# Attention output as (P x) W_V in place of P (x W_V), with x also loaded token by token, cached K pages read in the X phase, and the first two units multiplied in turn

## The chip, the cores and the metric

The program runs on all 8 cores of one Trainium2 chip. Each core owns 64 of the 512 prompt tokens and one of the 8 sample sequences, reads all the weights for itself, and exchanges nothing with the others. The metric is the device time in microseconds (us) of the slowest core; lower is better.

## The reference, cut to what matters

One decoder layer in float32. Only the parts that the change touches are written out.

```python
u = rmsnorm(x, g_mix)                       # 2048 features; prompt 512 tokens, sample 1 token per sequence
q, k, v, z, xbc, dt = split(u @ w_in)       # q, k, v, z: 1024 columns each; xbc: 1536; dt: 16
# prompt: 8 heads, two softmax maps per head, causal, ALiBi
w = softmax(s[0]) - lam * softmax(s[1])     # [queries, keys] per head
o = w @ v                                   # v = u @ w_v, 128 columns per head
# sample: the same over 2048 cached keys (16 pages of 128 rows) and the new one
o_s = w[:p] @ v_past + w[p:] @ v_new
# outputs also hold k and v of every token
h = h + concat(attn_norm(o), ssm(...)) @ w_out
h = h + square(relu(rmsnorm(h) @ w_up)) @ w_down
y = final(h + ple_gate(...))
```

## The kernel before

The work is cut into 206 **units**, each a 1 MiB piece of a weight matrix: 128 rows x 2048 floats. A table, `ORDER`, lists the steps; `UNITS` lists the units in the order in which they are loaded. For every unit four things happen:

- SyncE's queue loads it into a slot `raw` of a ring (L502) after waiting, on `unit_done`, for the unit that held the slot before;
- ScalarE copies it, rounded, into a slot `wh` (L523);
- VectorE writes the remainder, `raw - wh`, over the raw slot as `wl` (L806);
- TensorE multiplies `wh` by both halves of the activations and `wl` by their high half, so every float32 product becomes three passes.

There are two parts. The **first part**, 44 units, makes q, k, v, z, x/B/C and dt. "Full" units (kinds X, B, K, V) are the stationary operand, one 128x128 block at a time, and the normed input `uhl` of all 516 columns (512 token positions and the sample's, padded) moves past, as two halves of 258 columns: 96 matmuls a unit, of which `full_hi` issues 64 (L1345) and `full_lo` 32 (L1362). "Owned" units (Q, Z, C) are needed for the core's own 65 tokens alone: there the 65 columns of `uhl` are stationary and the weights move, 512 columns at a time, in 12 matmuls (L1387 and L1391). The order is X0, two units of Q, X1, two of Q, ... X7, two of Z; then C, B; then K0 to K7; then V0 to V7. In this part four raw slots and three wh slots serve all units, because `uhl` (16 tiles of input) and the raw input take the rest of the memory.

Around these units, `side(s)` on each engine issues the rest after step `s`: the causal convolution of each X and B tile on VectorE (L901, L908), with ScalarE's bias and sigmoid; the state-space mixer in the K steps; the sample's attention over 16 gathered K pages in steps `S_K+7` to `S_K+14` (GpSimd multiplies even pages and VectorE odd ones, L1279 and L1019, and VectorE reduces them all, L1020); the prompt's softmax, one head in every second step of the V steps; the transposes of V (L1597) and the product `P V` (L1587); and 16 gathered V pages, weighted and summed on VectorE and GpSimd (L1081, L1292, L1073).

The **second part**, 162 units (PLE, OUT, UP, DN, GT), has only owned units, as 12 matmuls of 512 columns each. By then the memory of `uhl` is free and the ring has ten raw slots; a unit of this part can be loaded only when its slot is, and the slots inside `uhl` come free while the last V unit is multiplied.

Engines run their own programs in order. The queue of SyncE is one too: a load that waits for a slot holds back all later ones.

## Time and profile before

| | |
|---|---|
| median of 3 runs | 972.87 us (971.99 to 973.91) |
| the profiled execution's own time | 977.11 us |
| its span on the slowest core | 975.6 us (all cores: 968.9 to 975.6) |
| mean granted clock of TensorE | 0.979 to 0.985 of 2.4 GHz |
| busy: TensorE, VectorE, ScalarE, GpSimd | 93%, 73%, 52%, 13% of the span |
| bytes moved | 242.3 MB, mean 248 GB/s |
| chain that ended last | TensorE 54%, DMA 24%, VectorE 8% |

The span is what the profiler sees between a core's first and last instruction. The profiled execution took 977.11 us, 1.5 us more than its span, and 0.4% more than the median of the runs. A busy share is a mean over two parts with different limits, so the views by stretch tell more than the shares.

### The profile page before, as it was taken

Reading aid. Unit: us, or ns where it says so; the run is one execution under the profiler, and the core shown is the slowest. Engines: PE = TensorE matmul, PEld = TensorE weight load, DVE = VectorE, ACT = ScalarE, POOL = GpSimd, SP = SyncE. Lnnn points to the kernel's source line nnn. Section 1 sums busy time; section 2 is a strip of 40 time slices with the busy share of each in tenths; the row PEclk is TensorE's granted clock in tenths of the full one; section 3 lists DMA queues with packets and bytes.
Section 4 is the critical chain, followed back from the end, with each engine's and each line's share of the span. In section 5 each row is a group of like instructions: output and inputs, shape, how many; then the busy total and the mean of one; then the engine's idle time right before and its main releaser. Section 6 shows DMA issues by size and latency. Waiting matters only on the chain.

```text
span 975.6 us, 14626 instructions; the slowest of 8 cores (968.9 to 975.6 us)
## 1 busy us (share of the span) xinstructions
PE 910.7 (93%) x5329; PEld 668.0 (68%) x5329; DVE 712.9 (73%) x628; ACT 510.2 (52%) x450; POOL 126.8 (13%) x111
## 2 busy tenths in 40 slices
PE   4979999999999979998999999999999999999995
PEld 4859898899799979998655556555554544544453
DVE  5657655566458965787599998888777777777785
ACT  5644543434121223322677777777665666666673
POOL 0021010123226720542000030000000000000000
PEclk9979999999999989999899999999999999999998
DMA  8664564535456645669799999999999999999990
GB/s 263 217 171 130 178 210 132 173 113 85 87 173 216 207 139 91 196 198 309 223 318 338 341 340 336 337 341 338 336 338 339 341 335 335 343 338 342 330 330 30
DMA packets 42309, 242.30 MB, mean 248 GB/s; under 512 B 9216, under 2 KB 9728, under 8 KB 16128
## 3 DMA queue, kind: packets, MB, share of 16 engines
q1 hardware_dynamic: 31392, 220.46, 69.0%
q0 software_dynamic: 4608, 16.78, 5.4%
q10 hardware_dynamic: 6240, 4.13, 2.0%
q8 instruction: 44, 0.72, 0.3%
q14 instruction: 25, 0.20, 0.1%
HBM read 239.19 MB, written 2.17 MB: 247 GB/s over the span
## 4 chain that ended last, share of the span: by engine, by line
PE 54%; DMA 24%; DVE 8%; issue 7%; ACT 4%; POOL 1%; SPq 1%; ACTq 0%; DVEq 0%; POOLq 0%
DMA raw<-in_w 22%; PE ps L1387 16%; PE ps L1345 15%; PE ps L1391 9%; PE ps L1362 7%; DVE wl L806 3%; ACT wh L523 3%; DMA xt<-in_x 1%; DMA page<-in_cache_k,pidx 1%; PE ps L1438 1%; PE ps L1587 1%; PE ps L1618 1%; PE ps L1608 1%; DVE vsum L1081 1%; PE ps L1677 1%
## 5 line engine op out<-in xcount | busy, mean ns | idle before, releaser
L806 DVE TENSOR_TENSOR wl<-raw,wh 128x2048 fp32r<-128x2048 f32 (+1 forms) x208 | 479.8, 2314 | 128.9 <-ACT wh L523 127.7
L523 ACT ACTIVATE wh<-raw 128x2048 fp32r<-128x2048 f32 (+1 forms) x208 | 391.8, 1895 | 126.8 <-DMA raw<-in_w 115.2
L1345 PE MATMUL ps<-uhl,wh 128*128 128x258 f32 x1600 | 211.6, 293 | 25.6 <-ACT wh L523 20.8
L1345 PEld LDWEIGHTS ps<-uhl,wh 128*128 128x128 f32 x1600 | 204.5, 197 | 32.3 <-issue 31.5
L1387 PE MATMUL ps<-wh,u 128*65 128x512 f32 x640 | 161.7, 394 | 0.6 <-DVE u L1180 0.5
L1387 PEld LDWEIGHTS ps<-wh,u 128*65 128x65 f32 x640 | 84.5, 136 | 58.3 <-issue 3.1
L1362 PE MATMUL ps<-uhl,wl 128*128 128x258 f32 x776 | 98.2, 284 | 0.0
L1387 PE MATMUL ps<-wh,hid 128*65 128x512 f32 x384 | 96.7, 394 | 0.6 <-ACT wh L523 0.6
L1362 PEld LDWEIGHTS ps<-uhl,wl 128*128 128x128 f32 x776 | 94.8, 189 | 0.5 <-issue 0.5
L1391 PE MATMUL ps<-wl,u 128*65 128x512 f32 x320 | 87.5, 394 | 3.7 <-DVE wl L806 3.6
L1387 PEld LDWEIGHTS ps<-wh,hid 128*65 128x65 f32 x384 | 51.1, 135 | 38.9 <-issue 4.8
L1391 PEld LDWEIGHTS ps<-wl,u 128*65 128x65 f32 x320 | 42.4, 135 | 37.3 <-issue 9.1
L1387 PE MATMUL ps<-wh,mix 128*65 128x512 f32 x256 | 64.9, 395 | 1.2 <-ACT wh L523 1.2
L1391 PE MATMUL ps<-wl,hid 128*65 128x512 f32 x192 | 53.2, 399 | 7.6 <-DVE wl L806 6.7
L1308 POOL TENSOR_TENSOR et<-et,ry 128x396 f32<-128x396 f32 x1 | 1.0, 952 | 390.2 <-DVE ry L1192 390.2
L1387 PEld LDWEIGHTS ps<-wh,mix 128*65 128x65 f32 x256 | 33.9, 136 | 24.1 <-issue 2.0
L1391 PEld LDWEIGHTS ps<-wl,hid 128*65 128x65 f32 x192 | 22.6, 135 | 37.1 <-issue 27.5
L583 ACT ACTIVATE cs<-xr,vec 128x512 f32<-128x512 f32 x10 | 8.2, 816 | 57.0 <-DVE xr L881 41.4
L1387 PE MATMUL ps<-wh,uhl 128*65 128x512 f32 (+1 forms) x160 | 37.0, 375 | 0.0
L1391 PE MATMUL ps<-wl,mix 128*65 128x512 f32 x128 | 35.0, 395 | 1.3 <-DVE wl L806 1.1
L740 ACT ACTIVATE tok<-ps 65x512 f32<-65x512 f32 x32 | 18.6, 587 | 30.0 <-PE ps L1391 26.3
L901 DVE SCALAR_TENSOR_TENSOR cs<-xr,vec,cs 128x512 f32<-128x512 f32 x30 | 22.5, 752 | 12.4 <-ACT cs L583 10.3
(312 smaller groups left out, 760.9 us busy)
## 6 DMA issues: line engine op xcount, KB each, us to landing
raw<-in_w SPq DMA_DIRECT2D x204, 1024.0 KB, 17.7
xt<-in_x SPq DMA_DIRECT2D x8, 516.0 KB, 11.4
raw<-in_w SPq DMA_DIRECT2D x4, 512.0 KB, 17.6
tab<-in_tables ACTq DMA_DIRECT2D x1, 651.0 KB, 14.3
ht<-in_x ACTq DMA_DIRECT2D x1, 528.0 KB, 5.4
st<-in_state ACTq DMA_DIRECT2D x1, 512.0 KB, 9.6
out_ssm_p<-xdd ACTq DMA_DIRECT2D x1, 512.0 KB, 4.3
out_ssm_s<-st ACTq DMA_DIRECT2D x1, 512.0 KB, 4.7
```

The source lines that it names most:

```text
L523: A(wh[HSLOT[w]][:, part_], raw[SLOT[w]][:, part_], ACT.Copy).then_inc(hi_done, 1)
L740: A(tok[g % 2][OWNED], ps[OWNED, g % 4], ACT.Copy).then_inc(tok_cp, 1)
L806: tt(wl[SLOT[w]][:, part_], raw[SLOT[w]][:, part_], wh[HSLOT[w]][:, part_].bitcast(F32), ALU.subtract).then_inc(lo_done, 1)
L901: ins = stt(cs[n % 2], xr[n % 2][:, i:i + SEQ], cw[:, n, i:i + 1], cs[n % 2], ALU.mult, ALU.add)
L1081: ins = stt(vsum[:, cols], page[p % 4][:, cols], ws[:, p, h:h + 1], vsum[:, cols], ALU.mult, ALU.add)
L1345: mm(ps[:, bank_pair(f) + i, 0:TH], block_of(w, k, False), uhl[:, k, part_, i * TH:(i + 1) * TH], start=k == 0 and part_ == 0, stop=False)
L1362: last = mm(ps[:, bank_pair(f) + i, 0:TH], block_of(w, k, True), uhl[:, k, 0, i * TH:(i + 1) * TH], start=False, stop=k == (LATE if w == 0 ...
L1387: mm(acc, stationary_of(rows[q], part_), moving_of(q, False), start=first and q == 0 and part_ == 0, stop=False)
L1391: last = mm(acc, stationary_of(rows[q], 0), moving_of(q, True), start=False, stop=final and q == len(rows) - 1)
L1438: last = mm(ps[0:m, b + i, 0:TH], wdthl[:, k, 0:m], uhl[:, k, x, i * TH:(i + 1) * TH], start=k == 0 and x == 0, stop=k == KT - 1 and x == 1)
L1587: last = mm(ps[:, 6, o0:o0 + OWN], vtok[:, c, h * P:(h + 1) * P], wt[h % 2][:, c], start=c == 0, stop=c == 3)
L1608: last = mm(ps[:, 6, c * OWN:(c + 1) * OWN], sco[h % 2][:, c * P:(c + 1) * P], rmat[h % 2], start=True, stop=True)
```

## The change

The prompt's attention output is regrouped. Before, `v = u W_V` was made for all 516 columns and then `P v` per head. Now `P x` is made first, for the core's own 64 queries: for each of 16 feature tiles `k`, the keys' raw inputs (kind T, `x` laid out token by token, a new input of 4 MiB loaded and split like a weight) are stationary, and the probabilities `pt` of all eight heads, already multiplied by each key's `rstd`, move past as 512 columns (`mix_input`, 12 matmuls). ScalarE and VectorE take the result out of PSUM, times `g_mix`, as a high and a low part. Then `project` multiplies `W_V` (kinds VA, VB) as stationary 128x128 blocks by those 64 columns and, in the same matmul, by the 65 columns of the core's own normed input, which gives v for the outputs: 260 columns for the high weights, two pieces of 66 for the low ones. VectorE adds the two parts on reading PSUM. Group 0 (four heads) is projected in the steps PA, one feature tile behind `mix_input`; group 1 in the steps PB.

Moved with it: the last four Z units go from the X phase to just after K7; the prompt's softmax of heads 0 to 6 goes into the K steps and head 7 to the Z steps; the K pages go from the K steps to steps 11 to 18, in the X phase; the gate of the state-space mixer goes from the K and V steps to PA; ScalarE now weights the even V pages (8 activations each), GpSimd the odd ones, and VectorE only adds. The slots are laid out anew: 7 raw and 4 wh slots from the Z steps on, ten raw slots in the second part, three of them free only after the last V unit. At the start x is loaded in 5 pieces in place of 8, units X0 and X1 are both loaded in halves, and both are multiplied in turn as the tiles of x arrive; the small work (dt weights, lambda) moves behind step 3. The second part is otherwise unchanged. In the code, `A` is ScalarE's activation, `stt` a VectorE operation, `mm` a matmul.

```diff
-OWN_FIRST = [("Q", t) for t in range(8)] + [("Z", t) for t in range(8)]
+OWN_FIRST = [[("Q", 2 * t), ("Q", 2 * t + 1)] for t in range(4)] + [[("Z", t)] for t in range(4)]
...
-for k in "KV":
-    for t in range(8):
-        steps(k, t, [(k, t)])
-        steps(k + "lo", t, [])
+for t in range(8):
+    steps("K", t, [("K", t)])
+    steps("Klo", t, [])
+for t in range(4):
+    steps("Z", t, [("Z", 4 + t)])
+for k in range(KT):
+    steps("PA", k, [("T", k // 4), ("VA", k // 4)] if k % 4 == 0 else [])
+for j in range(4):
+    steps("PB", j, [("VB", j)])
...
-RAW_LATER = [SPARE, V_RAW[4], V_RAW[5], V_HI[5], V_RAW[6], 7, 8, 9, 10, V_RAW[7]]
+RAW_MID, HI_MID = [K_RAW[4], K_RAW[5], K_RAW[6], 7, 8, 9, K_RAW[7]], [K_HI[5], K_HI[6], K_HI[7], 10]
+RAW_LATER = RAW_MID[2:] + RAW_MID[:2] + [SPARE, 11, 12]
...
+        S_KP = 11
+        SC_AT = {S_K + 7: 0, S_K + 8: 1, S_K + 9: 2, S_K + 10: 3, S_K + 11: 4, S_K + 12: 5, S_K + 14: 6, S_F: 7}
+        B_AT = {s + 2: h for s, h in SC_AT.items()}
...
+                if kind == "PA":
+                    px_done(act, t)
+                    if t >= 2:
+                        wv_done(act, t - 2)
+                    for g in range(2):
+                        dst = mpx[:, 4 * (t % 2):4 * (t % 2) + 4] if g == 0 else mpx_b[:, t]
+                        A(dst[:, :, 0:OWN], pair(ps[:, PX_BANK[t % 2], 256 * g:256 * g + 256], OWN), ACT.Copy,
+                          scale=gmix[:, t:t + 1]).then_inc(px_hi, 1)
...
+                    for g in range(2):
+                        dst = mpx[:, 4 * (t % 2):4 * (t % 2) + 4] if g == 0 else mpx_b[:, t]
+                        dve.wait_ge(px_hi, 2 * t + 2)
+                        stt(dst[:, :, OWN + 1:2 * OWN + 1], pair(ps[:, PX_BANK[t % 2], 256 * g:256 * g + 256], OWN),
+                            gmix[:, t:t + 1], dst[:, :, 0:OWN].bitcast(F32), ALU.mult, ALU.subtract)\
+                            .then_inc(px_lo, 1)
...
-                if S_K + 7 <= s < S_K + 15:
-                    for p in range(2 * (s - S_K - 7), 2 * (s - S_K - 7) + 2):
+                if S_KP <= s < S_KP + 8:
+                    for p in range(2 * (s - S_KP), 2 * (s - S_KP) + 2):
...
+            def first_two_units():
+
+                us = (("X", 0), ("X", 1))
+                for half in range(2):
+                    k0 = half * KT // 2
+                    for k2 in range(k0, k0 + KT // 2, 2):
+                        pe.wait_ge(u_lo, k2 + 2)
+                        for u in us:
+                            if k2 == k0:
+                                pe.wait_ge(hi_done, pieces(W[u], half))
+                            for k in (k2, k2 + 1):
+                                products(u, k, False)
+                    for u in us:
+                        pe.wait_ge(lo_done, pieces(W[u], half))
+                        for k in range(k0, k0 + KT // 2):
+                            last = products(u, k, True, k == KT - 1)
...
+            def mix_input(k):
+
+                w, q = W[("T", k // 4)], k % 4
+                acc = ps[:, PX_BANK[k % 2]]
+                if k == 0:
+                    pe.wait_ge(p_lo, NH)
+                    pe.wait_ge(a_sc, NH)
+                    pe.wait_ge(own_cp, OG_Z)
+                if k >= 2:
+                    pe.wait_ge(px_lo, 2 * (k - 1))
+                if q == 0:
+                    pe.wait_ge(hi_done, pieces(w, 0))
+                for c in range(4):
+                    for x in range(2):
+                        mm(acc, block_of(w, 4 * q + c, False), pt[:, c, x], start=c == 0 and x == 0, stop=False)
+                if q == 0:
+                    pe.wait_ge(lo_done, pieces(w, 0))
+                for c in range(4):
+                    last = mm(acc, block_of(w, 4 * q + c, True), pt[:, c, 0], start=False, stop=c == 3)
+                last.then_inc(unit_done if q == 3 else px_mm, 1)
...
+            def project(g, k):
...
+                pe.wait_ge(px_lo, 2 * KT if g else 2 * k + 1)
...
+                for h in range(4):
+                    mm(ps[:, 4 * g + h, 0:4 * own_n].rearrange("p (g n) -> p g n", g=2), block_of(w, 4 * q + h, False),
+                       both(g, k, h, 2 * own_n), start=k == 0, stop=False)
...
+                for h in range(4):
+                    last = mm(ps[:, 4 * g + h, 0:4 * own_n].rearrange("p (g n) -> p g n", g=2)[:, :, 0:own_n + 1],
+                              block_of(w, 4 * q + h, True), both(g, k, h, own_n + 1), start=False, stop=k == KT - 1)
```

TensorE at the start of the program. In these rows `wh` and `wl` are the two parts of a unit's weights (`wh_64`, `wl_54` of X0, `wh_65`, `wl_55` of X1) and `uhl` the input. Before, the end of X0, then X1, then the first unit of Q and the sum of squares (`part`, `ones`) with two more Q units:

```order
L1345 MATMUL ps<-uhl,wh_64 128x258 x4
L1351 MATMUL ps<-uhl,wl_54 128x258 x2
L1362 MATMUL ps<-uhl,wl_54 128x258 x8
L1345 MATMUL ps<-uhl,wh_65 128x258 x64
L1362 MATMUL ps<-uhl,wl_55 128x258 x32
L1387 MATMUL ps<-wh_66,uhl 65x512 x8
L1391 MATMUL ps<-wl_56,uhl 65x512 x4
L1328 MATMUL ps<-part,ones 128x258 x8
L1387 MATMUL ps<-wh_64,uhl 65x512 x8
```

In the change, X0 (`wh_65`, `wl_55`) and X1 (`wh_66`, `wl_56`) in turn:

```order
L1424 MATMUL ps<-uhl,wh_65 128x258 x8
L1424 MATMUL ps<-uhl,wh_66 128x258 x8
L1424 MATMUL ps<-uhl,wh_65 128x258 x8
L1424 MATMUL ps<-uhl,wh_66 128x258 x8
L1424 MATMUL ps<-uhl,wh_65 128x258 x8
L1424 MATMUL ps<-uhl,wh_66 128x258 x8
L1424 MATMUL ps<-uhl,wh_65 128x258 x8
L1424 MATMUL ps<-uhl,wh_66 128x258 x8
L1424 MATMUL ps<-uhl,wl_55 128x258 x16
L1424 MATMUL ps<-uhl,wl_56 128x258 x16
L1424 MATMUL ps<-uhl,wh_65 128x258 x8
L1424 MATMUL ps<-uhl,wh_66 128x258 x8
```

The high products of X1 moved between those of X0, two tiles of x at a time.

TensorE in the V steps before, one V unit: the high products with the transposed-V product `wt`, `vtok` and the transpose of `xr` behind them, the low products, the turned probabilities (`rmat`, `sco`) and the next head's scores (`kt`, `qbl`):

```order
L1345 MATMUL ps<-uhl,wh_64 128x258 x64
L1587 MATMUL ps<-wt_148,vtok 128x64 x4
L1597 MATMUL ps<-tab,xr_96 128x128 x4
L1362 MATMUL ps<-uhl,wl_56 128x258 x32
L1608 MATMUL ps<-rmat_152,sco_102 128x64 x4
L1618 MATMUL ps<-kt,qbl_151 128x512
```

What stands in the change where the V units were, in the steps PA 2 to 5: `pt` (probabilities) past the blocks of x (kind T), and `mv` (the mixed input and the core's own) past the blocks of W_V:

```order
L1477 MATMUL ps<-pt,wh_67 128x512 x8
L1481 MATMUL ps<-pt,wl_60 128x512 x4
L1503 MATMUL ps<-mv,wh_65 128x260 x4
L1508 MATMUL ps<-mv,wl_61 128x2x66 x4
L1477 MATMUL ps<-pt,wh_67 128x512 x8
L1481 MATMUL ps<-pt,wl_60 128x512 x4
L1503 MATMUL ps<-mv,wh_65 128x260 x4
L1508 MATMUL ps<-mv,wl_61 128x2x66 x4
L1477 MATMUL ps<-pt,wh_66 128x512 x8
L1481 MATMUL ps<-pt,wl_58 128x512 x4
L1503 MATMUL ps<-mv,wh_65 128x260 x4
L1508 MATMUL ps<-mv,wl_61 128x2x66 x4
```

The V units, their transposes and `P V` are gone; the scores moved ahead into the K steps.

VectorE in the X phase, around steps 10 to 12. Before, one period from an X tile to the next: the read out of PSUM (`xr`), the convolution, and the low parts of three units:

```order
L881 TENSOR_TENSOR xr_96<-ps,rstd 128x516
L901 SCALAR_TENSOR_TENSOR cs_98<-xr_96,vec,cs_98 128x512 x3
L806 TENSOR_TENSOR wl_56<-raw_46,wh_64 128x2048
L908 TENSOR_TENSOR cs_98<-cs_98,xr_96 128x512
L806 TENSOR_TENSOR wl_57<-raw_47,wh_65 128x2048
L806 TENSOR_TENSOR wl_54<-raw_44,wh_66 128x2048
L881 TENSOR_TENSOR xr_95<-ps,rstd 128x516
```

In the change, the same period with one owned unit in place of two and the K pages (`kpage`, `qbc`, `sc`) of two steps:

```order
L970 TENSOR_TENSOR xr_100<-ps,rstd 128x516
L990 SCALAR_TENSOR_TENSOR cs_102<-xr_100,vec,cs_102 128x512 x3
L1110 TENSOR_REDUCE sc<-kpage_76 128x16
L1109 TENSOR_TENSOR kpage_82<-kpage_82,qbc 128x1024
L1110 TENSOR_REDUCE sc<-kpage_82 128x16
L997 TENSOR_TENSOR cs_102<-cs_102,xr_100 128x512
L1110 TENSOR_REDUCE sc<-kpage_74 128x16
L1109 TENSOR_TENSOR kpage_75<-kpage_75,qbc 128x1024
L1110 TENSOR_REDUCE sc<-kpage_75 128x16
L872 TENSOR_TENSOR wl_58<-raw_48,wh_66 128x2048
L872 TENSOR_TENSOR wl_55<-raw_45,wh_67 128x2048
```

Six operations on K pages moved into each such period.

## Rows read from the trace of the kernel before

**Rows 1.** The page's GB/s in the span's 40 equal slices

```profile
GB/s 263 217 171 130 178 210 132 173 113 85 87 173 216 207 139 91 196 198 309 223 318 338 341 340 336 337 341 338 336 338 339 341 335 335 343 338 342 330 330 30
```

**Rows 2.** Stretches: length, busy us of PE, PEld, DVE, ACT, POOL (instructions), clock, DMA share, GB/s

```profile
458.30:951.00 492.70, 469.90 (x2079) 266.33 (x2079) 398.20 (x247) 337.23 (x249) 8.92 (x4) 0.99 0.98 331
458.30:484.00 25.70, 20.20 (x109) 14.51 (x110) 15.16 (x21) 13.14 (x18) 0.98 (x2) 0.87 0.76 234
672.00:951.00 279.00, 263.56 (x1119) 141.26 (x1117) 212.44 (x117) 181.42 (x117) 0.00 (x0) 1.00 0.99 337
951.00:975.60 24.60, 14.49 (x80) 9.60 (x78) 12.70 (x13) 9.52 (x12) 0.95 (x1) 0.86 0.08 31
```

**Rows 3.** SyncE's queue in order of time: start, length, loads issued

```profile
443.76 7.84 SPq L502 DMA_DIRECT2D raw<-in_w  x5
458.33 26.16 SPq L502 DMA_DIRECT2D raw<-in_w  x5
```

**Rows 4.** PE in order of time, one V unit: start, length (ends are modelled), matmuls

```profile
401.11 8.27 PE L1345 MATMUL ps<-uhl,wh 128*128 128x258 f32 x64
409.22 1.00 PE L1587 MATMUL ps<-wt,vtok 128*128 128x64 f32 x8
410.06 0.61 PE L1597 MATMUL ps<-tab,xr 128*128 128x128 f32 x4
410.42 4.09 PE L1362 MATMUL ps<-uhl,wl 128*128 128x258 f32 x32
...
415.70 8.27 PE L1345 MATMUL ps<-uhl,wh 128*128 128x258 f32 x64
```

**Rows 5.** PE in order of time in the X phase, the same columns

```profile
97.80 0.60 PE L1476 MATMUL ps<-tab,cs 128*128 128x128 f32 x4
98.15 2.10 PE L1387 MATMUL ps<-wh,uhl 128*65 128x512 f32 x8
...
101.01 1.99 PE L1387 MATMUL ps<-wh,uhl 128*65 128x512 f32 x8
102.84 1.08 PE L1391 MATMUL ps<-wl,uhl 128*65 128x512 f32 x4
103.76 7.87 PE L1345 MATMUL ps<-uhl,wh 128*128 128x258 f32 x64
111.47 4.00 PE L1362 MATMUL ps<-uhl,wl 128*128 128x258 f32 x32
```

**Rows 6.** PE in order of time at the start, with idle time before a row

```profile
43.25 2.02 PE L1387 MATMUL ps<-wh,uhl 128*65 128x512 f32 x8
...
65.25 10.48 PE L1345 MATMUL ps<-uhl,wh 128*128 128x258 f32 x64 [7.27 <-ACT wh L523]
...
86.24 7.88 PE L1345 MATMUL ps<-uhl,wh 128*128 128x258 f32 x64
```

**Rows 7.** The stretch of the K pages, columns as in the stretches above

```profile
303.00:357.00 54.00, 44.77 (x338) 43.14 (x336) 47.62 (x40) 12.39 (x14) 33.95 (x19) 0.91 0.60 190
```

**Rows 8.** DVE in order of time among the K pages, with idle time before

```profile
317.47 4.16 DVE L806 TENSOR_TENSOR wl<-raw,wh 128x2048 fp32r<-128x2048 f32 x1
...
327.82 1.22 DVE L1020 TENSOR_REDUCE sc<-page 128x16 f32<-128x1024 f32 x1 [2.00 <-POOL page L1279]
...
331.41 4.14 DVE L806 TENSOR_TENSOR wl<-raw,wh 128x2048 fp32r<-128x2048 f32 x1
```

**Rows 9.** DVE by line and shape up to 480 us: count, busy us, mean ns

```profile
L901 DVE SCALAR_TENSOR_TENSOR cs<-xr,vec,cs 128x512 f32<-128x512 f32 x30 | 22.5, 752 | 12.4 <-ACT cs L583 10.3
L1073 DVE TENSOR_TENSOR vsum<-vsum,page 128x1024 f32<-128x1024 f32 x8 | 9.8, 1220 | 0.3 <-DVE vsum L1081 0.3
L908 DVE TENSOR_TENSOR cs<-cs,xr 128x512 f32<-128x512 f32 x10 | 6.9, 688 | 6.7 <-ACT xr L602 6.7
L894 DVE TENSOR_TENSOR zt<-ps,rstd 128x264 f32<-128x264 f32 x2 | 0.9, 432 | 0.2 <-PE ps L1455 0.2
```

**Rows 10.** PE by line from 62 to 480 us: a plain float32 product

```profile
L1506 PE MATMUL ps<-xtok,btok 128*128 128x512 f32 x12 | 5.5, 598 | 0.7 <-POOL xtok L1253 0.7
```

665 lines of the change are left out of this document (362 added, 303 removed).

## The prediction, as made before the changed kernel was run

> **What bounds the kernel now.** I read the page's 40 slices first. The traffic stays between 85 and 323 GB/s in the first 20 slices and then lies at 317 to 343 until the end [rows 1]: two parts, the first bound by something else, the second by DMA. The view by stretches says it in numbers: from 458.3 to 951 us the DMA engines are 98% busy at 331 GB/s, and from 672 on TensorE is idle for 15 us of 279 although nothing but weights is missing [rows 2]. Behind the last weights lie 24.6 us that no edit touches [rows 2]. So the end is: the moment T1 at which the first part is over, plus the bytes then left over the rate, plus 24.6. T1 is where SyncE may load over the last V unit's slot, 458.3 [rows 3]. The first part itself is bound by TensorE: V unit follows V unit without a hole [rows 4], and so in the X phase [rows 5]. It has holes at the start [rows 6] and among the K pages [rows 7].
>
> **Part 1: what TensorE no longer does.** A full unit is 96 matmuls of 258 columns; 64 take 7.71 us from start to start, 120 ns each [rows 5], so 11.6 us. With it go the head's `P V`, 0.84, and the transposes of V, 0.36 [rows 4]. Eight times 12.8 is 102 us. The turned probabilities and the scores stay and only move.
>
> **Part 2: what it does instead.** `mix_input` is 12 matmuls of 512 columns. Eight of those take 1.83 us, 229 ns each, with 65 stationary columns [rows 5]; with 128 the load has 229 ns to hide in, and that it takes less is bounded by the transposes, four with 128 stationary columns in 0.35 us, 88 ns each [rows 5]. So 2.75 us a tile and 44 us in all. `project` is four matmuls of 260 columns at 121 ns and four of 132 columns. The trace has no rounded product of 132 columns: from below 88 ns (the transposes), from above 120 (258 columns). I take 105, between them because both ends have the same weight load: 0.90 us, 32 times, 29 us (27 to 31). The new products cost 73, and TensorE saves 29 (27 to 31).
>
> On the clock: TensorE is granted 1.00, that is 2.4 GHz, or 0.99 over the dense stretches, with all eight cores at work [rows 2]. The Trainium skill ("TensorE: Matmul & The Clock Gate", Part 1) says that dense matmuls on three cores of a die bring it to 13/16 of the clock. By that rule the new 73 us would be 90 and the saving 12; by the row it is 29, and I go by the row.
>
> **Part 3: holes that go.** In the 54 us among the K pages TensorE works 44.8 and is granted 0.91 [rows 7]: 9.2 us idle, and of the rest some 5 us at the lower level, which costs half, 2.5. With the pages gone from there, 11.7 us less.
>
> At the start, X2 waits 7.27 us for its high part and then takes 10.48 in place of 7.71 us [rows 6, 5]; X3 starts at 86.24. In the change X1's high products run while x still arrives, and rstd comes before the small work, but that work (VectorE and ScalarE, some 5 us with its waits) then stands ahead of the split of Q4. Following both queues with the durations of before, I get X1 done near 37.5 (43.25 before), X2 begun near 55 and X3 near 80: 6 us saved. Below it could be 2 (all of the moved work comes back), above 12 (hole and slow stretch both gone, and 2 of order).
>
> **Part 4: holes that come.**
> - *K pages in the X phase.* Among the pages VectorE goes from one low part to the next in 13.9 us, for four pages, one split and one read of PSUM, with 2.0 us of waiting for GpSimd, and its split takes 4.16 us there [rows 8]. Less 2.3 + 0.7 that leaves 10.9 us for four pages. In an X period it also has two splits (4.6), three taps of 0.75 and two operations of 0.69 [rows 9]: 3.6. Sum 19.1 us against 15 of TensorE (11.6 + 2.8 + transposes). Over four periods 16 too much; the dt products (7.6 us on TensorE) lie in one of them, and VectorE enters up to two units ahead. I take 9 (3 to 16).
> - *Heads in the K steps*: VectorE has 12 us of work in 14: 2 (0 to 4).
> - *The Z steps*: 11 us of products; VectorE must split four units (9.2) and do heads 6 and 7 and the sample's softmax, some 10 us in a chain that crosses to TensorE three times. 7 (4 to 10). `mix_input(0)` waits at its end.
> - *PA and PB.* A step has 3.65 us on TensorE. VectorE has two remainders of 256 elements, 0.43 each, one page sum of 1.22 [rows 9], 1.15 of splits on average, 0.36 of gate: 3.6, and GpSimd's page products slow it as in [rows 8]. If that costs 0.5 a step it is the bound, by 0.5; the last tile's hand-over adds 1. 9 (3 to 20).
>
> Sum for T1: -29 - 11.7 - 6 + 9 + 2 + 7 + 9 = -20; T1 near 438.
>
> **Part 5: the second part.** Before, it moves 163 MB from T1 on (492.7 us x 331 GB/s), and has a hole at first: 234 GB/s until 484 [rows 2], as SyncE's next load after 458.3 stands far behind, five loads in 26 us [rows 3], because head 7's chain holds back PLE0. In the change nothing is left of that chain. But three slots come free only with the last VB unit, so I count 5.5 units landed at T1 where seven had, 1.6 MB more; the residual's x (0.5 MB) moved ahead. 164 MB at 337 [rows 2] are 487 us: -5.5; with the old hole it would be +3. I take -4.5. T units add 4 MB to the first part, where the bandwidth is idle.
>
> Total -24.5. The profiled execution's 977.1 would become 952.6; against the median of 972.9 I forecast **948**.
>
> **Rivals.**
> 1. *The hand-over paces PA.* Each tile goes TensorE, ScalarE, VectorE, TensorE, with 2.75 us of cover. For it: VectorE's 3.6 of 3.65. Against: `project` runs one tile behind. At 4.9 us a step, 16 x 1.25 less the 9 counted: **959**. 0.17.
> 2. *The 132-column products are dear.* A plain float32 product of 512 columns takes 0.92 us (six, shown as twelve, in 5.5) [rows 10], four times the rounded one; were the narrow ones to run at that rate, 0.24 us in place of 0.105, 128 times: +17, **965**. Nothing in the trace has under 256 columns rounded, so nothing excludes it. 0.10. The Trainium skill ("PSUM — Partial Sum Buffer", Specifications) says that a non-contiguous access slows matmuls significantly; these write two pieces, so it points the same way.
> 3. *Few new holes.* Waits hidden in order: page stalls 3, Z 4, PA 3, start -12: **929**. 0.15.
> 4. *Slower.* The hand-over does not overlap: mix 2.75, two reads on ScalarE, two on VectorE, waits, project 0.90 is 5.7 a step, and that gives **972**, no gain; with the splits queued ahead of the reads, as both engines have them in two steps of four (2.1 a step on average), 7.8 and **1005**. It decides above 5.7 us a step. Against: the two PSUM banks and two halves of `mpx` alternate. 0.05.
>
> **Numbers.** The forecast has 0.50 (own range 939 to 957), the rivals 0.17, 0.10, 0.15, 0.05, and 0.03 is left for no difference. Within 0.2%, some 2 us, a measurement of this kernel can't tell from no change. The range of 932 to 966 cuts off most of rival 3's far side, rival 4 and little else. Faster 0.92, same 0.03, slower 0.05.
>
> **What would show it.** The saturated stretch begins near 438 with no hole; 512-column products with 128 stationary columns at 229 ns; the 132-column ones at 88 to 120 (over 200: rival 2); a PA step of 3.7 to 4.3 us (4.9: rival 1, 5.7: rival 4) with waits of TensorE for the remainders; in steps 11 to 18 VectorE near full and TensorE waiting 3 to 16 us for splits or reads; X3 begun near 80. I am wrong if the second part does not shift with T1, or if the page work costs more in the X phase than it gave back in the K steps.

## The result, and the profile after

The change made the kernel slower. The slowest core took 993.76 us in the median (990.86 to 1013.8, 4 runs) beside 973.39 of the kernel before on the same chip: a ratio of 1.0199, interval 1.0179 to 1.0220. The forecast was 948, so it missed by 46 us. In one of the four executions (1013.8) and in many of those below, the kernel before included, the cores of one die were granted a lower clock than the others (0.87 to 0.88 in the mean here, beside 0.94 to 0.97) and took longer; the ratio leaves that execution out, and the means below such dies. The profiled execution took 993.0 us, its span is 991.3 on core 0 (981.3 to 991.3 on the eight).

The page's GB/s in 40 slices, which answer to [rows 1]:

```profile
GB/s 258 230 217 128 197 123 231 196 169 2 128 147 89 45 166 226 171 248 236 299 329 342 342 337 338 335 345 343 327 345 344 339 334 341 340 334 340 343 318 26
```

The two parts are still there: here too the traffic is above 300 GB/s from the 21st slice on, to the last but one. New is a slice of 2 GB/s between 223 and 248 us: no slot came free there for some 20 us. The view by stretches (length, busy us of PE, PEld, DVE, ACT, POOL with instructions, clock, DMA share, GB/s), first the second part, which answers to [rows 2], then the stages of the first:

```profile
477.70:955.00 477.30, 456.65 (x1997) 252.61 (x1996) 385.05 (x233) 325.45 (x235) 7.96 (x2) 1.00 1.00 338
477.70:500.00 22.30, 19.79 (x103) 12.32 (x102) 15.33 (x19) 16.29 (x17) 0.00 (x0) 1.00 0.97 310
104.27:246.02 141.75, 125.75 (x934) 116.03 (x932) 98.84 (x101) 46.65 (x50) 44.54 (x46) 0.93 0.44 152
246.02:358.52 112.50, 108.00 (x807) 97.88 (x806) 62.27 (x99) 28.12 (x51) 15.46 (x10) 0.97 0.39 100
358.52:386.30 27.78, 19.34 (x76) 11.51 (x74) 19.00 (x34) 11.44 (x13) 1.90 (x1) 0.80 0.90 257
386.30:457.00 70.70, 64.43 (x328) 53.49 (x328) 55.16 (x58) 47.82 (x102) 32.87 (x19) 0.96 0.65 200
```

The second part behaves as forecast. It starts when the last VB unit is done (the first product of PLE begins at 477.49), without the hole of [rows 2], and runs at 338 GB/s. From T1 to the end of the span it takes 991.3 - 477.5 = 513.8 us where the kernel before took 517.3. The whole loss is in T1: 477.5, where 438 was forecast and 458.3 stood before. These are the slowest cores, and core 0 is a late one: in the median of the eight cores T1 moved from 458.2 to 474.1, by 15.9. Read the clock column beside the busy one: 0.93, 0.97, 0.80 and 0.96 where the dense X phase before (104 to 232 us) had 1.00. Most holes also slow the unit behind them.

Where TensorE waited, from 60 us on, the eight largest (in total, times, longest):

```profile
PE ps L1635 <- DVE cs L997: 10.7, 1, 10.7
PE ps L1503 <- DVE mv L940: 8.0, 6, 2.1
PE ps L1753 <- ACT qbl L741: 4.5, 1, 4.5
PE ps L1424 <- ACT wh L566: 4.0, 2, 2.2
PE ps L1526 <- DVE wl L872: 3.7, 2, 3.4
PE ps L1716 <- DVE rsu L1143: 3.5, 1, 3.5
PE ps L1477 <- ACT ztok L653: 2.8, 1, 2.8
PE ps L1700 <- DVE pr L1119: 2.1, 1, 2.1
```

The largest is at K0. TensorE in order of time there (the transposes, L1635, of the convolved B1 stand in its queue ahead of K0's low products):

```profile
199.66 7.97 PE L1424 MATMUL ps<-uhl,wh 128*128 128x258 f32 x64
207.47 4.00 PE L1424 MATMUL ps<-uhl,wl 128*128 128x258 f32 x32
...
214.48 9.43 PE L1424 MATMUL ps<-uhl,wh 128*128 128x258 f32 x64 [1.75 <-ACT wh L566]
234.60 1.09 PE L1635 MATMUL ps<-tab,cs 128*128 128x128 f32 x4 [10.70 <-DVE cs L997]
235.34 5.67 PE L1424 MATMUL ps<-uhl,wl 128*128 128x258 f32 x32
```

and VectorE between the read of B0 and the convolution of B1:

```profile
199.84 0.69 DVE L970 TENSOR_TENSOR xr<-ps,rstd 128x516 f32<-128x516 f32 x1
201.65 3.94 DVE L990 SCALAR_TENSOR_TENSOR cs<-xr,vec,cs 128x512 f32<-128x512 f32 x3 [1.12 <-ACT cs L630]
206.47 0.69 DVE L997 TENSOR_TENSOR cs<-cs,xr 128x512 f32<-128x512 f32 x1 [0.89 <-ACT xr L664]
207.08 1.21 DVE L1110 TENSOR_REDUCE sc<-kpage 128x16 f32<-128x1024 f32 x1
208.21 1.22 DVE L1109 TENSOR_TENSOR kpage<-kpage,qbc 128x1024 f32<-128x1024 f32 x1
209.53 1.22 DVE L1110 TENSOR_REDUCE sc<-kpage 128x16 f32<-128x1024 f32 x1
...
214.48 0.24 DVE L1032 SCALAR_TENSOR_TENSOR da<-dt,ea 128x80 f32<-128x80 f32 x1
219.21 1.22 DVE L1110 TENSOR_REDUCE sc<-kpage 128x16 f32<-128x1024 f32 x1 [4.48 <-POOL kpage L1341]
220.34 1.22 DVE L1109 TENSOR_TENSOR kpage<-kpage,qbc 128x1024 f32<-128x1024 f32 x1
221.66 1.22 DVE L1110 TENSOR_REDUCE sc<-kpage 128x16 f32<-128x1024 f32 x1
222.80 4.48 DVE L872 TENSOR_TENSOR wl<-raw,wh 128x2048 fp32r<-128x2048 f32 x2
227.20 0.69 DVE L970 TENSOR_TENSOR xr<-ps,rstd 128x516 f32<-128x516 f32 x1
...
233.65 0.69 DVE L997 TENSOR_TENSOR cs<-cs,xr 128x512 f32<-128x512 f32 x1 [2.16 <-ACT xr L664]
```

B1's products end at 211.5, but its read begins at 227.20, over 15 us late. In VectorE's queue stand ahead of it, after B0, a pair of K pages (3.6 us, done by 210.7), the dt chain (the small operations that make the time steps and decays, 4 us), a wait of 4.48 for GpSimd, a second pair (3.6) and two splits (4.4). From its read to 234.6 TensorE waits for a chain that goes between VectorE and ScalarE. GpSimd was late for its page since its decay mask, which waits for that same dt chain, stands ahead of it:

```profile
214.87 1.90 POOL L1329 TENSOR_TENSOR msk<-tab,da 128x1024 f32<-128x1024 f32 x1 [7.29 <-DVE da L1032]
216.73 2.37 POOL L1341 TENSOR_TENSOR kpage<-kpage,qbc 128x1024 f32<-128x1024 f32 x1
```

### The profile page after: what moved, and what is told of

Read it like the earlier page. It is cut to its first block, busy times and chain, and to the rows that moved or that the text cites. A ratio compares the mean times of both kernels' runs of the same rounds, so it can differ in the third digit from the quotient of the medians.

```text
span 991.3 us, 14069 instructions; the slowest of 8 cores (981.3 to 991.3 us)
## 1 busy us (share of the span) xinstructions
PE 901.2 (91%) x4921; PEld 637.5 (64%) x4921; DVE 724.7 (73%) x627; ACT 544.1 (55%) x537; POOL 115.5 (12%) x111
## 4 chain that ended last, share of the span: by engine, by line
PE 45%; DMA 26%; DVE 12%; issue 8%; ACT 7%; POOL 1%; DVEq 0%; ACTq 0%; SPq 0%; POOLq 0%
DMA raw<-in_w 25%; PE ps L1424 15%; PE ps L1522 12%; PE ps L1526 7%; DVE wl L872 5%; ACT wh L566 4%; DVE cs L990 2%; PE ps L1503 1%; PE ps L1477 1%; PE ps L1508 1%; PE ps L1585 1%; PE ps L1753 1%; PE ps L1744 1%; DMA kpage<-in_cache_k,pidx 1%; DVE vsum L1162 1%
## 5 line engine op out<-in xcount | busy, mean ns | idle before, releaser
L566 ACT ACTIVATE wh<-raw 128x2048 fp32r<-128x2048 f32 (+1 forms) x213 | 399.7, 1887 | 138.9 <-DMA raw<-in_w 124.7
L1424 PE MATMUL ps<-uhl,wh 128*128 128x258 f32 x1152 | 155.3, 298 | 20.5 <-ACT wh L566 18.1
L1424 PEld LDWEIGHTS ps<-uhl,wh 128*128 128x128 f32 x1152 | 150.6, 202 | 25.5 <-issue 25.0
L1424 PE MATMUL ps<-uhl,wl 128*128 128x258 f32 x576 | 75.7, 290 | 0.0
L1424 PEld LDWEIGHTS ps<-uhl,wl 128*128 128x128 f32 x576 | 72.2, 194 | 2.5 <-issue 2.4
L990 DVE SCALAR_TENSOR_TENSOR cs<-xr,vec,cs 128x512 f32<-128x512 f32 x30 | 29.8, 992 | 12.7 <-ACT cs L630 10.6
L1477 PE MATMUL ps<-pt,wh 128*128 128x512 f32 x128 | 35.5, 423 | 2.8 <-ACT ztok L653 2.8
L1304 POOL DMA_INDIRECT page<-in_cache_v,pidx x16 | 24.7, 1544 | 59.0 <-DVE vsum L1162 34.0
```

Source lines behind the costliest of these rows:

```text
L566: A(wh[HSLOT[w]][:, part_], raw[SLOT[w]][:, part_], ACT.Copy).then_inc(hi_done, 1)
L990: ins = stt(cs[n % 2], xr[n % 2][:, i:i + SEQ], cw[:, n, i:i + 1], cs[n % 2], ALU.mult, ALU.add)
L1304: pool.indirect_dma_start(dst, None, d[cache], bass.IndirectOffsetOnAxis(ap=pidx[:, p:p + 1], axis=0)).then_inc(landed_, 16)
L1424: last = mm(ps[:, bank_pair(f) + i, 0:TH], block_of(w, k, lo), uhl[:, k, part_, i * TH:(i + 1) * TH], start=k == 0 and not lo and part_ == ...
L1477: mm(acc, block_of(w, 4 * q + c, False), pt[:, c, x], start=c == 0 and x == 0, stop=False)
```

## The experiments

Eighteen kernels ran on three chips, which stood up to 0.8% apart. All are compared by the mean span of the cores of a die, over the dies with a mean granted clock of 0.966 or more, with the kernel before on the same chip; the interval of a ratio is two standard errors over those dies. "To control" is the difference to before less that of the control, +16.7; with the control's own error two standard errors of it are 1.3 to 2.4 us, so differences of 2 us between runs are not shown. By the slowest core the control is 1.0193 (1.0158 to 1.0228).

| run | mean span | before | difference | ratio | to control |
|---|---|---|---|---|---|
| c_after (control) | 983.7 | 967.0 | +16.7 | 1.0173 (1.0163 to 1.0183) | |
| e1_no_k_pages_after | 967.0 | 968.9 | -1.9 | 0.9980 (0.9969 to 0.9991) | -18.6 |
| e2_no_k_pages_before | 956.1 | 968.9 | -12.8 | 0.9867 (0.9857 to 0.9878) | |
| e3_odd_first | 982.6 | 968.9 | +13.7 | 1.0141 (1.0129 to 1.0154) | -3.0 |
| e4_own_qbl | 986.1 | 968.9 | +17.2 | 1.0177 (1.0169 to 1.0186) | +0.5 |
| e5_store_behind | 987.2 | 973.7 | +13.6 | 1.0139 (1.0123 to 1.0155) | -3.1 |
| e6_small7 | 987.7 | 973.7 | +14.0 | 1.0144 (1.0127 to 1.0160) | -2.7 |
| e7_serial | 989.7 | 973.7 | +16.0 | 1.0165 (1.0151 to 1.0179) | -0.7 |
| e8_sample_later | 985.4 | 973.7 | +11.8 | 1.0121 (1.0098 to 1.0144) | -4.9 |
| e9_pool_all | 990.0 | 966.2 | +23.8 | 1.0246 (1.0232 to 1.0261) | +7.1 |
| e10_no_odd_products | 979.1 | 966.2 | +13.0 | 1.0134 (1.0119 to 1.0149) | -3.7 |
| e11_no_v_pages | 975.2 | 966.2 | +9.0 | 1.0093 (1.0079 to 1.0108) | -7.7 |
| e12_together | 967.5 | 966.2 | +1.3 | 1.0014 (0.9999 to 1.0029) | -15.4 |
| e13_turn_inter | 975.1 | 967.0 | +8.2 | 1.0084 (1.0071 to 1.0098) | -8.5 |
| e14_px_first | 970.0 | 967.0 | +3.1 | 1.0032 (1.0017 to 1.0046) | -13.6 |
| e15_both | 978.5 | 967.0 | +11.5 | 1.0119 (1.0103 to 1.0135) | -5.2 |
| e16_z_twice | 991.3 | 967.2 | +24.1 | 1.0249 (1.0241 to 1.0257) | +7.4 |
| e17_together_2 | 966.8 | 967.2 | -0.4 | 0.9996 (0.9984 to 1.0007) | -17.1 |

For where a difference arises, the second table has the start (us, median over the eight cores of one execution, the profiled one) of the high products of some units, of the first mixed input (PA) and of PLE, that is T1:

| run | X4 | X7 | B0 | K0 | K1 | K4 | PA | PLE |
|---|---|---|---|---|---|---|---|---|
| c_after | 101.6 | 148.4 | 179.7 | 210.9 | 242.9 | 296.8 | 382.7 | 473.6 |
| e1_no_k_pages_after | 102.0 | 148.9 | 175.3 | 203.8 | 222.9 | 276.8 | 363.1 | 453.9 |
| e3_odd_first | 102.1 | 148.9 | 179.0 | 211.6 | 240.4 | 294.2 | 380.6 | 471.0 |
| e5_store_behind | 101.8 | 148.7 | 179.7 | 211.4 | 243.1 | 291.4 | 378.4 | 470.2 |
| e6_small7 | 98.8 | 145.7 | 177.0 | 208.0 | 240.7 | 294.5 | 381.0 | 472.9 |
| e7_serial | 103.7 | 150.5 | 181.2 | 212.2 | 244.2 | 298.2 | 384.0 | 474.2 |
| e8_sample_later | 101.9 | 148.7 | 181.3 | 212.5 | 244.9 | 298.9 | 381.2 | 471.5 |
| e9_pool_all | 101.6 | 148.7 | 182.2 | 216.7 | 248.6 | 302.5 | 388.9 | 480.2 |
| e12_together | 98.6 | 145.9 | 176.3 | 208.5 | 236.1 | 285.1 | 368.9 | 458.8 |
| e13_turn_inter | 98.9 | 145.9 | 177.4 | 210.4 | 244.2 | 292.6 | 376.1 | 466.1 |
| e14_px_first | 98.2 | 145.2 | 176.4 | 207.7 | 234.8 | 283.3 | 366.4 | 459.6 |
| e16_z_twice | 102.1 | 157.5 | 188.1 | 219.8 | 251.9 | 305.8 | 392.3 | 483.1 |

**What the K pages cost, after and before.** VectorE's part of the edit (GpSimd's product is gone too, and the same in the kernel before):

```diff
-                        if p % 2 == 0:
-                            dve.wait_ge(k_mul, p // 2 + 1)
-                        else:
...
-                            step(tt(kpage[b], kpage[b], qbc, ALU.mult))
-                        dve.tensor_reduce(sc[:, p], kpage[b].rearrange("p (h n) -> p h n", n=DK), AX, ALU.add)\
...
+                        dve.wait_ge(k_in[b], 16 * (p // 4 + 1))
+                        dve.memset(sc[:, p], 0.0).then_inc(k_red, 1)
```

> The changed kernel with the products and reductions of the sixteen K pages left out (the sample's scores over the cache are set to zero; the pages are still gathered). Theory P: page work in the X phase is the largest item behind the missed forecast. Between the start of X4 and the start of K1's high part TensorE shows 16.9 us of idle time and some 5.7 at the slow clock in the changed kernel; without pages both should nearly go, and the second part should pass it on: 993.8 less 17 to 22, so 972 to 977, ratio to the kernel before 0.998 to 1.004. Rival Q: VectorE is late there for other reasons (splits, convolution, dt chain), or what is won is lost at the next wait (the query blocks before K4, the Z steps): then at most 8 us, 986 or more.

> The kernel before with the same page work left out of its K steps. The prediction priced the holes there at 11.7 us (9.2 idle, 2.5 clock). If so 973.4 less 10 to 13: 960 to 963, ratio 0.987 to 0.990. Rival: the second part has slack at its start and passes only part of it on: 966 to 970. The difference to the run of the changed kernel without pages is what the regrouping alone is worth: minus 29 and its own holes.

Measured: 18.6 us in the changed kernel, 12.8 in the one before. So moving the pages cost 6 us net, where the prediction had them gain 2.7 (11.7 less 9). The second table says where: with and without pages X7 starts at the same time. By B0 4.4 us have been lost, by K0 7.1, by K1 20.0; T1 has 19.7 and the whole kernel passes on 18.6. Without pages TensorE on core 0 at the same place, beside the rows of K0 above:

```profile
204.25 7.95 PE L1417 MATMUL ps<-uhl,wh 128*128 128x258 f32 x64
213.97 0.63 PE L1628 MATMUL ps<-tab,cs 128*128 128x128 f32 x4 [1.77 <-DVE cs L997]
214.35 4.09 PE L1417 MATMUL ps<-uhl,wl 128*128 128x258 f32 x32
```

Even without pages in either, the regrouped kernel is 10.9 us slower than the one before (-1.9 against -12.8): the pages are only part of the miss.

**The hand-over with GpSimd.**

```diff
-                    for p in range(2 * (s - S_KP), 2 * (s - S_KP) + 2):
+                    for p in (2 * (s - S_KP) + 1, 2 * (s - S_KP)):
```

with GpSimd's `msk` (the decay mask) moved behind its page product, and its gathers of the next pages behind both reductions of the pair before.

> The changed kernel, complete, with VectorE taking the odd page of each pair first (its own product), then the one that GpSimd multiplies, and GpSimd's decay mask behind its page product in step 18. VectorE waited 11.9 us for GpSimd in three waits before (3.8, 3.6, 4.5), the last of them right ahead of the 10.7 us hole at K0. Theory P1: this hand-over makes the backlog; with 2.4 us of its own work in front, VectorE's waits fall to some 4 us and TensorE's hole at K0 by 7 to 8: 993.8 less 6 to 9, 985 to 988. Rival P2: the load itself (19 us of work in a period of 15) makes it: less than 3 us, 991 or more.

Measured -3.0: the hole at K0 is 7.6 us on core 0, where it was 10.7 in the profile above and 12.2 in the control's. Less than P1 and about P2's bound, so the hand-over is a part, not the whole. Nor are all three waits GpSimd's own doing: ahead of the first two (3.8 and 3.6 us) its product had itself waited for the gathered page to land, for the first one 4.71 us:

```profile
159.97 2.39 POOL L1341 TENSOR_TENSOR kpage<-kpage,qbc 128x1024 f32<-128x1024 f32 x1 [4.71 <-DMA kpage<-in_cache_k,pidx]
```

What earlier gathers would give was not tried.

**VectorE's load or GpSimd's help.** In the first, GpSimd multiplies both pages of a pair; in the second nobody multiplies the odd ones.

```diff
-                    tt(kpage[p % 4], kpage[p % 4], qbc, ALU.mult).then_inc(k_mul, 1)
+                    for q in (p, p + 1):
+                        pool.wait_ge(k_in[q % 4], 16 * (q // 4 + 1))
+                        tt(kpage[q % 4], kpage[q % 4], qbc, ALU.mult).then_inc(k_mul, 1)
```

```diff
-                            dve.wait_ge(q_cp, 2)
-                            step(tt(kpage[b], kpage[b], qbc, ALU.mult))
```

> The changed kernel, complete, with all sixteen products of K pages on GpSimd (2.4 us each) and only the sixteen reductions on VectorE, which loses 9.8 us of work. Theory L (VectorE's load over the period makes the 22 us): the time falls by 6 to 10, ratio to the kernel before 1.010 to 1.014. Theory C (contention: VectorE's operations stretch while GpSimd multiplies, and it waits for the product that now comes later): no gain or a loss, 1.018 to 1.030.

> The changed kernel with VectorE's eight products of odd pages left out (those pages are reduced as they landed); all sixteen reductions and GpSimd's eight products stay. VectorE loses the same 9.8 us as in the run with all products on GpSimd, without its contention. Leaving the whole page work out gave 22 us for 29.3 us of VectorE's work. Theory L: 6 to 10 of them are here, ratio 1.010 to 1.014. Rival: the holes come from the order (pages ahead of the splits and of the convolution in VectorE's queue) and from waits for GpSimd, whatever the load: less than 4 us, 1.016 or more.

Measured +7.1 and -3.7: the same 9.8 us of VectorE's work less, and 10.8 us between the two. VectorE by line from 130 to 250 us on core 0, first the control, then with all products on GpSimd (count, busy us, mean ns, idle before and what ended it):

```profile
L1110 DVE TENSOR_REDUCE sc<-kpage 128x16 f32<-128x1024 f32 x16 | 19.5, 1217 | 11.5 <-POOL kpage L1341 10.7
L990 DVE SCALAR_TENSOR_TENSOR cs<-xr,vec,cs 128x512 f32<-128x512 f32 x15 | 17.6, 1173 | 6.8 <-ACT cs L630 5.7
```

```profile
L990 DVE SCALAR_TENSOR_TENSOR cs<-xr,vec,cs 128x512 f32<-128x512 f32 x15 | 23.4, 1563 | 6.8 <-ACT cs L630 5.7
L1105 DVE TENSOR_REDUCE sc<-kpage 128x16 f32<-128x1024 f32 x16 | 19.1, 1214 | 21.3 <-POOL kpage L1337 21.3
```

A tap takes 752 ns without company ([rows 9]; 751 in the same window of the run without pages), 1173 in the control, 1563 here, and VectorE waits 21.3 us for products in place of 10.7. Theory C held, though which of its two halves, stretch or wait, costs more is not shown. The load alone gave 3.7 us, less than theory L wanted and what the rival allowed.

**Order at K0, and cover.** This kernel stands on the five edits together (below) and moves B1's turn a step back, with the odd page between read and taps; ScalarE's load of the sample's state moves with it:

```diff
-TURN_AT = {**{2 * n + 4: n for n in range(8)}, S_K - 1: 8, S_K: 9}
+TURN_AT = {**{2 * n + 4: n for n in range(8)}, S_K - 1: 8, S_K + 1: 9}
```

> The five edits together, and for the X phase: the turning of B1 stands behind K0's low products on TensorE (one step later), and on VectorE the odd page's product and reduction stand between the read of an X or B tile and its taps, where it waits for ScalarE's first tap. Theory O (order of queues makes much of what the pages cost): the hole of 7 us before K0's low products goes, and 1.1 us of VectorE's waiting per period; K1 starts 5 to 9 us earlier, time minus 5 to 8 against the run with five edits. Theory L (VectorE's load over the stretch): what goes at K0 comes back one step later, at K1, whose products need the same chain: minus 0 to 3.

The other issues the products of Z0 to Z3 a second time, ahead of the first:

```diff
+                if (kd, t0) == ("Z", 0):
+                    owned_products(ps[0:m, 6, 0:width], lambda k, x: uhl[:, k, x, PREV:PREV + m],
+                                   range(q * n, (q + 1) * n),
...
```

> The changed kernel with the products of the four Z units in the X phase issued twice (48 more matmuls of 512 columns, 11.0 us of TensorE's work between X4 and C; that part of z is then the double). Theory L: VectorE paces the stretch from X5 to K1, and moving four Z units out of it took the cover that the pages would have needed. Then work added on TensorE is mostly free: K1 begins 0 to 4 us later, time plus 0 to 4 against the changed kernel, ratio 1.019 to 1.024. Rival: the stretch is TensorE's and the hole at K0 a matter of order alone: plus 9 to 11, ratio 1.028 to 1.031.

The moved turn lost 6.9 us against the five edits alone; neither theory had a loss. On core 0 the hole moved behind K0 and grew (7.74, ahead of the decay products), and a second came ahead of K0 (5.60, at transposes that wait for the dt chain; the odd page now stands in front of that chain, but no run shows its part alone):

```profile
212.09 1.10 PE L1613 MATMUL ps<-tab,tok 69*128 69x72 f32 x4 [5.60 <-DVE dab L1029]
...
214.92 10.10 PE L1430 MATMUL ps<-uhl,wh 128*128 128x258 f32 x64 [0.88 <-ACT wh L566]
...
238.87 0.58 PE L1653 MATMUL ps<-da,tab 128*128 128x16 f32 x2 [7.74 <-ACT btok L669]
```

Three of the four units, 8.3 us of extra products, stand ahead of X7, which starts 9.1 us later: there TensorE had no slack to give. With the fourth they are 11.0, of which 9.0 stand at K1 and 7.4 in the time. On core 1 the wait for `wl` fell from 3.1 to 0.3 us, but the hole at K0, 12.2 in the control, fell by 1.5 only:

```profile
PE ps L1642 <- DVE cs L997: 10.7, 1, 10.7
```

My theory L of a backlog that builds up over the X phase fell with it. What the rows show is a local chain, from B0's read to B1's, and these two runs fit it: cover given earlier does not reach it, and moving one link of it moves the hole. That its links add up to the whole hole is read from the rows; no run takes them out one by one.

**The query blocks.** The first edit gives `qbl` its own memory, cleared at the start; the second adds, on ScalarE:

```diff
-                if s == S_K + 7:
-                    act.wait_ge(st_new, 2)
-                    act.dma_start(d_out["ssm_s"], st).then_inc(sst_out, 16)
...
+                    if h == 0:
+                        act.wait_ge(st_new, 2)
+                        act.dma_start(d_out["ssm_s"], st).then_inc(sst_out, 16)
```

> The changed kernel with the two query blocks in memory of their own, cleared at the start, in place of clearing them on GpSimd after the sample's copy. TensorE waited 4.5 us for the first block between K3 and K4 and its next unit took 10.2 in place of 7.9 to 8.3 us. Theory: both go and are passed on: minus 6, 987 to 989. Rival: the wait goes to the next link (VectorE's score read after the sample state, which the first score's PSUM bank and the row factors need): minus 0 to 2, 992 to 994.

> As the run with query blocks of their own, and on ScalarE the store of the sample's state, which waits for VectorE's two state updates (5.2 us in the changed kernel's profile), stands behind the first two query blocks in place of ahead of them. If that store is what held the first block back, TensorE's wait of 4.5 us between K3 and K4 and the slow stretch behind it go: 993.8 less 5 to 7, 987 to 989. Rival: the first head's row factors are then late instead (the score read on VectorE still waits for the stored state): minus 0 to 3, 991 to 994.

The first gave nothing, and the same row stood in its profile: my theory that the clearing held the block back was wrong. In the changed kernel ScalarE shows what did, a store waiting in front, and TensorE the slow unit behind the hole:

```profile
297.33 0.34 ACTq L716 DMA_DIRECT2D out_ssm_s<-st  x1
297.77 1.09 ACT L741 ACTIVATE qbl<-qt 64x64 f32<-64x64 f32 x4 [5.15 <-DVE st L1094]
299.50 10.19 PE L1424 MATMUL ps<-uhl,wh 128*128 128x258 f32 x64
```

With the store behind, K4 starts 5.6 us sooner after K1 (48.3 in place of 53.9), and 3.1 reach the end, no more than the rival allowed: behind K4 TensorE now waits 1.79 us for the head's scores on VectorE.

**The start.** The small work behind step 7 (`if s == 3` becomes `if s == 7` on ScalarE and VectorE), and X0 and X1 in turn undone:

```diff
-                    for k2 in range(k0, k0 + KT // 2, 2):
-                        pe.wait_ge(u_lo, k2 + 2)
-                        for u in us:
...
+                    for u in us:
+                        pe.wait_ge(hi_done, pieces(W[u], half))
+                        for k2 in range(k0, k0 + KT // 2, 2):
...
```

> The changed kernel with the small work (dt weights, lambda) behind step 7 in place of step 3, on ScalarE and VectorE. Theory: at step 3 it holds the splits of the next units back; TensorE waits 1.9, 0.4 and 2.2 us there and runs one unit 1.6 us slower. Behind step 7 it is covered: X3 begins 4 to 6 us earlier, 993.8 less 4 to 6 if it is passed on, 988 to 990. Rival: the loads are late there anyway (the start is bound by bytes), or what is won is lost again at the backlog around K0, since VectorE, not TensorE, paces that: less than 2, 992 or more.

> The changed kernel with X0's and X1's high products of each half one unit after the other, in place of in turn by two tiles of x. The prediction gave the turn order some 6 us at the start, together with the root ahead of the small work; measured, X0 and X1 ended 1.0 us earlier than before. Theory: the turn order as such is worth something (TensorE would otherwise have half the work while x arrives): without it X1 ends 2 to 6 us later and the time rises by as much, 996 to 999. Rival: data sets the start, since TensorE is dense from 18.8 us on in either order: within 1 us of 993.8.

Measured -2.7 and -0.7 (no difference). The small work did cost at its new place: X4 starts 2.8 us sooner, less than the theory's 4 to 6, and of that only 0.7 is seen at T1, on another chip than the control's. The turn order is worth 2.1 us at X4, and nothing of it is left at T1.

**The Z steps.** The three steps of the sample's softmax one step later on each engine (`S_F` becomes `S_F + 1`, and so on).

> The changed kernel with the three steps of the sample's softmax one step later each (behind Z5, Z6 and Z7). In the Z steps TensorE waited 2.1 us for its first factor and 3.5 for its sums, and two units ran 1.5 to 2 us slower each. Theory: the chain is longer than its cover of one Z unit, and shifted by a unit it hides: the Z steps fall from 27.8 to 21 to 23 us, time 993.8 less 4 to 7, 987 to 990. Rival: VectorE's queue (four splits of 2.3, head 7, the chain) is full there and only the name of the wait changes: less than 2.

Measured -4.9. The Z steps fell from 27.8 to some 24 us, not to 21 to 23: one wait of 4.6 us is left in them.

**The V pages, and the order in PA.** First the V pages' products and sums left out; then, on the five edits, the mixed input read ahead of the splits (`px_read(s)` ahead of `hi_upto` and `lo_upto`).

> The changed kernel with the V pages' products (ScalarE, GpSimd) and sums (VectorE) left out of the steps PA; the pages are still gathered. In PA TensorE waited some 8 us in six waits for the remainders of the mixed input. Theory: VectorE's and ScalarE's queues, filled by the pages, make those waits: without pages a step falls to 3.75 us, minus 7 to 9 us, ratio 1.011 to 1.013. Rival: the hand-over of a tile itself is longer than its cover (rival 1 of the prediction), then at least half of the waits stay: minus 0 to 4.

> The five edits together, and in the steps PA ScalarE and VectorE read the mixed input out of PSUM ahead of their splits of the next units, in place of behind them. Leaving out the V pages gave some 8 us, so the waits for the remainders come from what fills those queues. Theory: the splits (1.9 and 2.3 us, in two steps of four) stand in front of the reads and make most of them; with the reads first TensorE's waits in PA fall from 8 to under 3 us, minus 4 to 6 against the run with five edits. Rival: it is the pages' sum and ScalarE's eight weightings (2.4 us) of the step before: minus 0 to 2.

Without V pages -7.7; the waits for remainders on core 0 fell from 8.0 us to this:

```profile
PE ps L1498 <- DVE mv L936: 3.0, 3, 1.7
```

With the reads first the time is 1.8 us above that of the five edits, within the error, where 4 to 6 less was expected; PA and PB took 93.2 us in place of 89.9. My idea that splits ahead of the reads make the waits was wrong; the pages' work makes most of them.

**Together.** The control and three combinations.

> The changed kernel once more, unchanged, on the chip of the three runs with it: the control for differences of a few microseconds. 1.018 to 1.022 of the kernel before, means of a die's cores 13 to 18 us above it.

> The changed kernel, complete, with the five edits together: query blocks of their own, the state's store behind them, odd pages first and the decay mask behind, the sample's softmax a step later each, the small work behind step 7. Measured singly they gave about 4 (first two), 4, 7 and 1 us. If they add up: 993.8 less 13 to 17, ratio 1.003 to 1.007. Rival: they overlap, since several take from the same backlog of VectorE: less 7 to 10, 1.010 to 1.013.

> All seven edits together. If both theories of the two runs beside it hold, minus 9 to 14 against the run with five edits, which stood level with the kernel before: 0.986 to 0.991 of the kernel before. If neither, 0.998 to 1.001.

> The five edits together, and the wait for the copy of the last Z rows ahead of the second feature tile in place of the first. The run with the five edits was level with the kernel before. The new edit takes at most the 0.9 us that TensorE still waited there: 0.997 to 1.002 of the kernel before.

The five edits add up within the error: singly 3.0, 3.1 (two of them), 2.7 and 4.9, in sum 13.7, and together 15.4, which brings T1 from 473.6 to 458.8. All seven edits lose 10.2 us against the five, as neither of the two theories they rest on had held. With the last wait moved too the kernel stands at 0.9996 (0.9984 to 1.0007) of the one before: no complete version here beats it.

## Why the prediction was wrong

The model of the end held: everything ends at T1 plus a bandwidth-bound second part. T1 moved by +19.2 and the span by +15.7, so the second part gave 3.5 where 4.5 was forecast. (The time moved by 20.4: the profiled execution of the kernel before was itself some 4 us above its median.) The working failed inside T1. Term by term, from the rows of core 0:

| term of T1 | forecast | measured | from |
|---|---|---|---|
| new products less V units | -29 | -28 | 16 x 2.81, 32 x 0.92, less 102 |
| K pages gone from the K steps | -11.7 | -12.8 | e2 |
| start | -6 (-12 to -2) | +0.5 | X4 at 104.27, before 103.76 (medians of the cores: 101.9, 103.4) |
| K pages in the X phase | +9 (3 to 16) | +22 | idle 16.0, slow clock some 6; e1: 18.6 |
| heads in the K steps | +2 (0 to 4) | +7 | idle 4.5, K4 2.3 slower |
| Z steps | +7 (4 to 10) | +15 | 27.8 less 13 of products (four units 11.0, two turned heads and a score 2.2) |
| PA and PB | +9 (3 to 20) | +14 | 91.2 less 74.4 and 2.6 of gate and turns |

The misses are 1, -1, 6.5, 13, 5, 8 and 5, together some 37 of the 39.5 us by which T1 missed 438; the rest stands in no term.

**Products: right within 1 us.** Eight `mix_input` products take 1.90 us (238 ns each, taken: 229) and four 0.92, `project` 0.49 and 0.40:

```profile
409.10 2.06 PE L1477 MATMUL ps<-pt,wh 128*128 128x512 f32 x8
411.00 1.08 PE L1481 MATMUL ps<-pt,wl 128*128 128x512 f32 x4
411.92 0.65 PE L1503 MATMUL ps<-mv,wh 128*128 128x260 f32 x4
412.41 0.56 PE L1508 MATMUL ps<-mv,wl 128*128 128x132 f32 x4
412.81 1.95 PE L1708 MATMUL ps<-sgz,ones 128*128 128x66 f32 x16
```

So a product of 132 columns takes 100 ns (0.40 / 4; taken: 105). Rival 2 is out. What the Trainium skill ("PSUM — Partial Sum Buffer", Specifications) says of non-contiguous access does not show in these rows, though both write two pieces: 260 columns take 122 ns, and 258 in one piece 120. TensorE's clock is 1.00 from 477.7 to 955 us with all eight cores at work; by this row the Trainium skill's rule of 13/16 ("TensorE: Matmul & The Clock Gate", Part 1) did not take the saving, as the trace of before had said. A clock near 13/16 (0.81) does stand in other traces: in the last run of the table cores 4, 6 and 7 were granted 0.82 from 480 to 955 us, core 0 beside them 1.00.

**The failed step: K pages in the X phase.** The price was VectorE's work over an X period (19.1 us against 15), and the four periods were taken as alike but for the dt products. They aren't. Up to X7 the pages cost nothing (e1); they cost from B0 on, and most (12.9 of 20.0 us) between K0 and K1. Between B0 and B1 a C unit gives TensorE only 3 us of products, and the dt chain and the decay mask stand in the queues of VectorE and GpSimd ahead of B1's convolution. I priced a page pair against average cover and never followed the one tile, B1, whose turn stands ahead of K0's low products. The price of contention was also put on the wrong operation: splits ran at 2.28 us there, and the taps stretched. It is the largest single miss, 13 us by the rows and 9.6 by e1 (18.6 less 9), not the whole: by e1 and e2 the move of the pages makes 5.8 of the 16.7 us by which the kernel is slower, and 10.9 stand without any pages.

**The start.** X0 and X1 ended at 42.26, not 37.5. TensorE was dense only from 18.81 on. Ahead of it are waits for X1's high part and for x; that x came in larger pieces with two halves of weights between is the likely reason, not tested:

```profile
16.14 2.06 PE L1424 MATMUL ps<-uhl,wh 128*128 128x258 f32 x8 [1.47 <-ACT wh L566]
18.81 8.26 PE L1424 MATMUL ps<-uhl,wh 128*128 128x258 f32 x48 [0.60 <-DVE uhl L887]
```

X2 did come 5.1 us sooner (60.17, [rows 6]), near the forecast of 55 only in direction, and 4 of them were lost again by X3 (85.16, forecast 80); e6 got 2.8 us back there.

**K and Z steps.** In the K steps the work summed well and the order did not: a store on ScalarE waited for VectorE with the query block behind it (e5). The prediction had gone by the load of each engine, and not by the order of ScalarE's queue. In the Z steps the chain was named rightly, but priced without the clock: three holes of 2.1, 3.5 and 2.8 us pulled the mean clock to 0.80: TensorE is busy for 19.3 us with 13 us of products, some 6 more.

**PA and PB, and the rivals.** 14 us is within the range; rival 1, the hand-over as the pace, is half right: waits in 6 of 16 steps, and most of the cost is the V pages' (e11, 7.7). Rival 3 is out. Rival 4 gave the sign a chance of 0.05 by a serial hand-over, which did not come: a PA step takes 4.3 us in the mean, the upper end of the forecast, and most take 3.7 to 4.9. Two of them, with a wait and a slow unit behind it, took 5.6 and 6.4, as this one, which ends at 441.07 and began at 434.70:

```profile
439.76 0.76 PE L1503 MATMUL ps<-mv,wh 128*128 128x260 f32 x4 [2.09 <-DVE mv L940]
441.07 3.29 PE L1477 MATMUL ps<-pt,wh 128*128 128x512 f32 x8
```

The kernel became slower in part by a way that I had listed under what would make me wrong (page work costing more than it gave back, 18.6 against 12.8) and had not priced as a rival. That the loss came from many holes at once was on no list. Two figures of the prediction are misread, and nothing rests on them: [rows 1] has 85 to 309 and then 318 to 343 GB/s with a last slice of 30, and rival 3's terms give 927, not 929.
